# A two-layer mixed-attention backbone step on one core: order of the first loads, of the join between the layers and of the last fixed expert step, with constant products in four waits of TensorE

### What is the reference?

```python
def _modulation(cvec, w, b):
    m = jax.nn.silu(cvec) @ w + b
    return tuple(t[:, None, :] for t in jnp.split(m, 6, axis=-1))
def _even_mixer(h, w_in, gate_b, ...):
    qa, ka, va, oa, ga, qkv_b, zb, bb, ab = _split(h @ w_in, EVEN_SPLIT_WIDTHS)
    ...
def _odd_qkv(h, w_qkv):
    q, k, v = _split((h @ w_qkv).astype(jnp.float32), (HC * HD, KVH * HD, KVH * HD))
def _hier_moe(h, w_grp, b_grp, w_er, b_er, w_gate, w_up, w_down):
    ...                                   # top group, then its top 2 experts: gates[t, e]
    a = jnp.einsum('td,edf->tef', t, w_gate)
    u = jnp.einsum('td,edf->tef', t, w_up)
    hid = jax.nn.silu(a) * u * gates[:, :, None]
    y = jnp.einsum('tef,efd->td', hid, w_down)
# per layer l: h = x * (1 + scale) + shift with scale, shift from _modulation
# x = layer_norm(ALPHA * x + gate * mixer(h)); the same again around _hier_moe
```

### Which lines change?

- First loads: of the 19 constant tiles only 5 come first, the other 14 (64 KB each) go behind the first modulation row, on another queue; `iotas` and `masks` go behind X. Most transposes of X stand before the last piece of the modulation row; ScalarE's reads of them still follow that row. The gate columns are accumulated in four groups of 32 output partitions instead of one, and a product with a constant adds the groups.
- Last fixed expert step, both layers: on VectorE `hidden` (a copy that the down product waits for) stands ahead of `rows_out` of the expert before.
- Join: one modulation piece of layer 1 comes before everything; the `qkv` load is cut in two, one half behind the first four reads of the experts' rows; transposes and normalisation go by `rows_ahead`.
- `keep_running`: products of constants that nothing reads, 5 ahead of `rank`, 11 ahead of `tok`, 6 ahead of the first expert's transposes (in both layers) and 10 at the join.

```diff
@@ -37,6 +37,7 @@
 N_CONST = 19
+FIRST_CONST = 5
@@ -110,7 +111,7 @@
             "out0": {1: (1, 0, 0), 3: (1, 0, 1), 5: (1, 0, 2), 7: (1, 0, 3)},
-            "qkv2": {0: (1, 1, 0), 2: (1, 1, 1), 4: (1, 1, 2)}, "qkv0": {1: (1, 1, 3), 3: (1, 2, 0)},
+            "join": {0: (1, 1, 0)}, "qkv2": {1: (1, 1, 1), 3: (1, 1, 2)}, "qkv0": {1: (1, 1, 3), 3: (1, 2, 0)},
@@ -136,6 +137,11 @@
+def rows_ahead(t):
+    return ((0,), (1, 2), (3,), (4,), ())[t]
@@ -147,7 +153,7 @@
-    out += [(("qkv", 2), 1), (("qkv", 0), 2)] + mod("qkv2", 0) + [(("qkv", 1), 0)] + mod("qkv0", 1) + mod("qkv1", 1)[0:1] + mod("qkv1", 2)[1:]
+    out += mod("join", 0) + [(("qkv", 2), 1)] + mod("qkv2", 0)[0:1] + [(("qkv", 0), 2)] + mod("qkv2", 0)[1:] + [(("qkv", 1), 0)] + mod("qkv0", 1) + mod("qkv1", 1)[0:1] + mod("qkv1", 2)[1:]
@@ -203,8 +209,9 @@
+    u += unit_fills("join", 0)
     u += [x for n in (2, 0, 1) for t in range(TILES)
-          for x in (hT(1, range(2) if t == 0 else range(t + 1, min(t + 2, TILES))) if n == 2 else [])
+          for x in (hT(1, rows_ahead(t)) if n == 2 else [])
@@ -221,6 +228,8 @@
             at = 0
+        if e == ("open", 1, 1):
+            at = BANKS - 1
@@ -310,7 +319,7 @@
         GAIN = SLOTS[:, 1, 4608:5632].rearrange("p (g c) -> p g c", g=2)
-        GATEST = Z[0:32, 7680:7680 + T]
+        GATEST = Z[:, 7680:7680 + T]
@@ -658,7 +667,7 @@
                 return 2 if item[0] == "in" else 4
-            return 3 if item[0] == "moe" else 2 if item[0] == "mod" and item[3] == 0 else 1
+            return 3 if item[0] == "moe" else 2 if item[0] == "qkv" or item[0] == "mod" and item[3] == 0 else 1
@@ -718,7 +727,7 @@
         def _(sp):
-            def load(item):
+            def load(item, halves=range(2)):
@@ -736,7 +745,7 @@
                     sp.wait_ge(yb_var, TILES)
-                elif n > PIECES:
+                elif n > PIECES and 0 in halves:
@@ -765,7 +774,9 @@
                     w = ins["w_qkv_odd"][0].rearrange("(k p) n -> p k n", p=P)
-                    sp.dma_start(slot_cols(n, KT, 512), w[:, :, item[1] * 512:(item[1] + 1) * 512]).then_inc(a, 16)
+                    for h in halves:
+                        k = slice(4 * h, 4 * h + 4)
+                        sp.dma_start(slot_cols(n, KT, 512)[:, k], w[:, k, item[1] * 512:(item[1] + 1) * 512]).then_inc(a, 16)
@@ -857,21 +868,24 @@
-            def load_rows(l, count_):
+            def load_rows(l, count_, behind_two=None):
...
                         sp.dma_start(YT[c][:, t, :], yg_dram[a:a + P, :]).then_inc(y_loaded[t], 16)
+                    if t == 1 and behind_two is not None:
+                        behind_two()
...
             load(later[0])
-            load_rows(0, spread)
+            load(later[1], (0,))
+            load_rows(0, spread, lambda: load(later[1], (1,)))
             load_router(1)
-            for item in later[1:]:
+            for item in later[2:]:
@@ -910,7 +924,7 @@
             pool.memset(SD[:, 0], 0.0).then_inc(pool_const, 1)
-            pool.wait_ge(x_loaded, 32)
+            pool.wait_ge(x_loaded, 64)
@@ -921,6 +935,7 @@
                            allow_slow_non_contiguous=True).then_inc(lnt_loaded, 16)
+            pool.dma_start(CST[:, FIRST_CONST:N_CONST, :], ins["consts"][:, FIRST_CONST:N_CONST, :]).then_inc(gain_loaded, 16)
@@ -940,7 +955,7 @@
-            pool.wait_ge(gain_loaded, 32)
+            pool.wait_ge(gain_loaded, 48)
@@ -1131,14 +1146,14 @@
         def _(act):
-            act.dma_start(CST[:, :, :], ins["consts"]).then_inc(const_loaded, 16)
+            act.dma_start(CST[:, 0:FIRST_CONST, :], ins["consts"][:, 0:FIRST_CONST, :]).then_inc(const_loaded, 16)
...
             act.dma_start(convrow, ins["delta_conv_w"][0].rearrange("j (m p) -> (j m) p", p=P)).then_inc(const_loaded, 16)
-            act.dma_start(IOTA, ins["iotas"]).then_inc(const_loaded, 16)
-            act.dma_start(mask_in, ins["masks"]).then_inc(const_loaded, 16)
...
             act.dma_start(X[:, 1:TILES, :], ins["x_sample"][0].rearrange("(t p) n -> p t n", p=P)).then_inc(x_loaded, 16)
+            act.dma_start(IOTA, ins["iotas"]).then_inc(x_loaded, 16)
+            act.dma_start(mask_in, ins["masks"]).then_inc(x_loaded, 16)
@@ -1212,7 +1227,7 @@
                 b = take(("gatesT", h))
-                act.activation(GATEST[:, 320 * h:320 * h + 320], b[0:32, 0:320], ACT.Copy).then_inc(unit_out, 1)
+                act.activation(GATEST[:, 320 * h:320 * h + 320], b[:, 0:320], ACT.Copy).then_inc(unit_out, 1)
@@ -1495,9 +1510,12 @@
                     if n == 2:
-                        for a in (range(2) if t == 0 else range(t + 1, min(t + 2, TILES))):
+                        if t == 0:
+                            scale_rows(0, 0)
+                        for a in rows_ahead(t):
+                            modulate(1, a)
+                        for a in rows_ahead(t + 1) if t + 1 < TILES else ():
                             scale_rows(0, a)
-                            modulate(1, a)
@@ -1558,7 +1576,7 @@
-            dve.wait_ge(const_loaded, 96)
+            dve.wait_ge(x_loaded, 64)
@@ -1689,7 +1707,7 @@
             dve.wait_ge(rstd_ready, 1)
-            dve.wait_ge(gain_loaded, 32)
+            dve.wait_ge(gain_loaded, 48)
@@ -2075,8 +2093,8 @@
                 gated_values(i, i % 3)
+                hidden(i, i % 3)
                 rows_out(i - 1, (i - 1) % 3, (i - 1) // 3)
-                hidden(i, i % 3)
@@ -2205,7 +2223,7 @@
-            pe.wait_ge(const_loaded, 96)
+            pe.wait_ge(const_loaded, 64)
@@ -2228,14 +2246,14 @@
-            def mod_columns(l):
+            def mod_columns(l, finished=1):
...
                     i = pe.transpose(b[:, q * P:(q + 1) * P], MSUM[:, g % 2, q * P:(q + 1) * P], ident)
-                i.then_inc(unit_done, 1)
+                i.then_inc(unit_done, finished)
@@ -2244,12 +2262,15 @@
+            def row_transposes(l, t, g):
+                b = begin(("hT", l, t, g))
+                for q in range(4):
+                    i = pe.transpose(b[:, q * P:(q + 1) * P], X[:, t, (4 * g + q) * P:(4 * g + q + 1) * P], ident)
+                return i
...
                 for g in range(2):
-                    b = begin(("hT", l, t, g))
-                    for q in range(4):
-                        i = pe.transpose(b[:, q * P:(q + 1) * P], X[:, t, (4 * g + q) * P:(4 * g + q + 1) * P], ident)
-                    i.then_inc(unit_done, 1)
+                    row_transposes(l, t, g).then_inc(unit_done, 1)
@@ -2287,29 +2308,40 @@
             out_of(("cT",))
-            for j in range(PIECES):
-                mod_piece(0, 0, j)
-            mod_columns(0)
-            pe.wait_ge(x_loaded, 32)
-            transposes_of_x(0, 0)
-            for k in range(KT):
+            def later_rows(k):
...
                     i = pe.transpose(b[:, (t - 1) * P:t * P], X[:, t, k * P:(k + 1) * P], ident)
-                i.then_inc(unit_done, 1)
-            out_of(("hTlat", KT - 1))
+                return i
+            for j in range(PIECES - 1):
+                mod_piece(0, 0, j)
+            pe.wait_ge(x_loaded, 64)
+            ahead = 4
+            for g in range(2):
+                row_transposes(0, 0, g)
+            for k in range(ahead):
+                later_rows(k)
+            mod_piece(0, 0, PIECES - 1)
+            mod_columns(0, 1 + 2 + ahead)
+            for k in range(ahead, KT):
+                later_rows(k).then_inc(unit_done, 1)
...
                 for k in range(KT):
-                    i = pe.matmul(b[0:32, 0:320], w[:, k, :], HT[:, k, 320 * h:320 * h + 320],
-                                  start=(k == 0), stop=(k == KT - 1))
+                    g = k % 4
+                    if h == 0:
+                        out_of(("hTlat", k))
+                    i = pe.matmul(b[32 * g:32 * g + 32, 0:320], w[:, k, :], HT[:, k, 320 * h:320 * h + 320],
+                                  start=(k < 4), stop=(k >= 4))
...
             for t in range(TILES):
-                i = pe.transpose(b[:, 32 * t:32 * t + 32], GATEST[:, t * P:(t + 1) * P], CST[0:32, C_ID, 0:32])
+                i = pe.matmul(b[:, 32 * t:32 * t + 32], GATEST[:, t * P:(t + 1) * P], STACK, start=True, stop=True)
@@ -2608,6 +2640,11 @@
+            def keep_running(b, n):
+                for _ in range(n):
+                    pe.matmul(b, ones, CST[:, 0:4, :].rearrange("p n c -> p (n c)"), start=True, stop=True)
@@ -2642,8 +2679,9 @@
+                b = begin(("rank", l))
+                keep_running(b, 5)
                 pe.wait_ge(chosen, 2 * l + 2)
-                b = begin(("rank", l))
@@ -2653,6 +2691,7 @@
                 b = begin(("tok", l))
+                keep_running(b, 11)
@@ -2701,6 +2740,7 @@
+                keep_running(PS[:, 0, :], 6)
@@ -2740,8 +2780,10 @@
+            fill("join", 0)
...
             pe.wait_ge(ye2_ready, ETILES)
+            keep_running(begin(("hT", 1, 0, 0)), 10)
```

### What did one profiled run look like?

How to read it: one execution, slowest core, us unless ns; L and a number is a source line. 1 busy time by engine, 2 the same in 40 slices (tenths; PEclk the granted TensorE clock), 3 DMA queues, 4 the chain that set the end, 5 groups by cost and what they waited for, 6 DMA issues and landing times. The chain is left out here.

```text
span 1696.5 us, 19388 instructions
## 1 busy us (share of the span) xinstructions
PE 1465.4 (86%) x6915; PEld 869.6 (51%) x6915; DVE 729.1 (43%) x1384; ACT 457.3 (27%) x1012; POOL 305.4 (18%) x457
## 2 busy tenths in 40 slices
PE   2899889999999997984999947998999966999970
PEld 0565574666588985442544423435665433444430
DVE  0101278227544456644432334123564873522228
ACT  0311211133354541121222213105665021222211
POOL 1100010000264432001433211000000002533210
PEclk8999989999999998996999978998999987999995
DMA  9342202341100014355899755545003053999844
GB/s 331 105 149 99 100 1 62 107 144 50 50 2 13 1 51 149 144 221 197 313 362 367 290 196 185 199 160 138 2 2 121 29 221 128 364 367 369 300 184 183
DMA packets 108240, 273.91 MB, mean 161 GB/s; under 512 B 19376, under 2 KB 21636, under 8 KB 101884
## 3 DMA queue, kind: packets, MB, share of 16 engines
q1 hardware_dynamic: 90956, 211.67, 35.2%
q0 software_dynamic: 15952, 56.93, 9.2%
q10 hardware_dynamic: 1248, 4.19, 0.7%
HBM read 244.65 MB, written 28.12 MB: 161 GB/s over the span
## 5 line engine op out<-in xcount | busy, mean ns | idle before, releaser
L2681 PE MATMUL PS<-SLOTS,Z 128*128 128x512 f32 x576 | 258.9, 603 | 4.2 <-ACT Z L1427 4.2
L2681 PEld LDWEIGHTS PS<-SLOTS,Z 128*128 128x128 f32 x576 | 108.9, 194 | 131.3 <-issue 131.3
L2260 PE MATMUL PS<-HT,SLOTS 128*128 128x320 f32 x640 | 174.9, 434 | 0.0
L2260 PEld LDWEIGHTS PS<-HT,SLOTS 128*128 128x128 f32 x640 | 120.8, 190 | 54.9 <-issue 5.7
L2700 PE MATMUL PS<-SLOTS,Z 128*128 128x512 f32 x288 | 131.6, 600 | 8.0 <-DVE Z L2048 8.0
L1033 POOL TENSOR_TENSOR SMALL<-SMALL 128x1 f32<-128x1 f32 x142 | 58.1, 409 | 291.0 <-DVE Z L2057 160.6
L2274 PE MATMUL PS<-SLOTS,HT 128*128 128x512 f32 x240 | 107.0, 606 | 1.8 <-DVE Z L1653 1.1
L2751 PE MATMUL PS<-SLOTS,HT 128*128 128x512 f32 x240 | 106.3, 599 | 0.0
L2057 DVE TENSOR_TENSOR Z<-Z 128x1024 f32<-128x1024 f32 x36 | 44.1, 1225 | 137.8 <-ACT Z L1442 129.5
L2044 DVE TENSOR_TENSOR Z<-Z,PS 128x256 f32<-128x256 f32 x36 | 15.2, 421 | 171.1 <-ACT Z L1433 171.1
L2700 PEld LDWEIGHTS PS<-SLOTS,Z 128*128 128x128 f32 x288 | 52.8, 193 | 61.9 <-issue 55.0
(11 more groups left out here) (423 smaller groups left out, 2291.0 us busy)
## 6 DMA issues: line engine op xcount, KB each, us to landing
SLOTS<-in_w_mod SPq DMA_DIRECT2D x23, 2048.0 KB
SLOTS<-in_w_gate SPq DMA_DIRECT2D x36, 1024.0 KB
SLOTS<-in_w_up SPq DMA_DIRECT2D x36, 1024.0 KB
SLOTS<-in_w_down SPq DMA_DIRECT2D x36, 1024.0 KB
SLOTS<-in_w_in_even SPq DMA_DIRECT2D x8, 2048.0 KB
Z<-expert_rows SPq DMA_DIRECT2D x20, 512.0 KB, 9.6
SLOTS<-in_w_qkv_odd SPq DMA_DIRECT2D x3, 2048.0 KB
h_rows<-Z POOLq DMA_DIRECT2D x10, 512.0 KB, 10.9
```

Of the source, the lines that this page charges most:

```text
L2260: i = pe.matmul(b[:, 0:320], w[:, k, m * P:(m + 1) * P], HT[:, k, 320 * h:320 * h + 320], start=(k == 0), stop=(k == KT - 1))
L2681: x = pe.matmul(PS[:, 2 + u, :].rearrange("p (m c) -> p m c", m=2), XGT[:, u, k, :], w[:, :, k, :], start=(k == 0), stop=(k == KT - 1))
```

### How long did it take before?

| | |
|---|---|
| measured time | 1698.11 us, median of 3 (1697.77 to 1699.38) |
| profiled execution | 1698.38 us, span 1696.5 us, mean granted clock 0.935 |
| busy in the span | PE 1465.4 us (86%), DVE 729.1 (43%), ACT 457.3 (27%), POOL 305.4 (18%) |
| first instruction of TensorE | 20.71 us, behind the load of the masks |
| DMA in 0 to 20 and 20 to 40 us | busy 0.92 and full, 262 and 392 GB/s |
| last piece of the first modulation row | starts at 39.73 us, behind its load |
| first matmul of `qa` | 64.92 us |
| `rank` and `tok` of layer 0 (L2647, L2658) | 763.86 and 776.57 us |
| DMA in 820 to 920 us, within the experts of layer 0 | 361 to 375 GB/s, TensorE busy all the time |
| last expert product of layer 0, first transposes of layer 1 | ends 993.0 us, 1017.10 us |
| granted clock at 1010 to 1025 us | 0.50 |
| last matmul of the program | before 1650 us; VectorE's last normalisation follows |

### What was predicted before the run?

The prediction took TensorE (86% busy) as the bound, with gains where it waits or runs at the half clock. Start 8, join 10, last fixed step 4.8 and routing 7 made about 30 us, so 1668 us, range 1655 to 1684.

### Faster or slower?

Change in run time: -1.4%.

The changed kernel took **1673.68 us** (median of 4 runs, 1671.38 to 1677.98) against 1698.74 us before: ratio 0.9856, 95% interval 0.9835 to 0.9877, so 25.1 us less. The forecast was 1668 us, 1655 to 1684.

A forecast was written before the change was run, and what follows sets the result against it.

The forecast's parts named there:

- Start, forecast 8 us: Kernel's start: last modulation piece about 2.5 us earlier, gate columns the rest of 7 to 8 us less; about 8 us.
- The 2 us that a lower clock was to take back: Opening of `qa`: a lower clock there may take back 2 us of what the start gains.
- Last fixed step, forecast 4.8 us: Last fixed expert step: the down product no longer stands behind 2.5 us of VectorE; twice, 4.8 us.
- Join, forecast 10 us: Join: modulation piece fills the long wait, first product needs one tile instead of two; 9 to 12 us earlier, counted 10.
- Routing, forecast 7 us: Both routings: constant products fit into the waits, first expert's product and transposes run faster; about 3.5 us a layer, 7.
- this loss: Waits with constant products: part of the gain may go as they start at the half clock and overrun; no size.
- The strongest one named: Constant products overrun each wait by 3 to 6 us, join rows 3 us later, expert weights bind: about 1704 us; slower 0.02.
- The experts' transfers: Experts' weight loads: part of the gain may be lost to transfers that move 370 GB/s for 100 us.

### Why was the prediction right, and where its terms missed?

**The main cause** of the 25 us is the start, with about half of it. With the changes at the start alone the kernel took 1685.4 us against 1698.0, 12.6 us less. The new order of the last fixed expert step took that to 1680.3, the new order at the join to 1674.7, and the constant products to 1673.7, which is no difference. The forecast of 1668 us was right in its direction and in its range, and 5.7 us too low. Of its four terms two were too high, by 5.3 and 3.2 us, and one was 3.2 us too low. That the total came so near is in part luck, as the start gave more than was counted and covered part of what the routing did not give.

**Start, forecast 8 us, measured 11.2 in the trace.** The forecast had the load of the last modulation piece 2.5 us earlier and 7 to 8 us from the gate columns, by the pace of four groups of output partitions and with half of the work under ScalarE's reads. The piece started 1.5 us earlier in the profiled execution (38.25 against 39.73 us) and 2.3 to 2.5 in those of five other kernels with the same order of loads; with the old order put back the time did not change (1673.9 us). For the gate columns the size was right: from ScalarE's last read of the transposes to `qa` it was 11.4 us before (53.48 to 64.92) and 3.6 after (50.13 to 53.70), 7.9 us less. With one group of partitions put back, only 2.5 us of it came back in the trace, and the time (1675.1 us) moved by less than can be told; the other 5.4 us come with the early start, in which the products begin while ScalarE still reads, one column block at a time. This does not make the groups the smaller half: each hides what the other would save, and the groups without the early start were not run. Missed altogether was the clock: transposes of X now run ahead of the last piece, which took 1.92 us instead of 3.58. The 2 us that a lower clock was to take back at the opening of `qa` were not lost: its first records took 0.28 us each, as before.

**Last fixed step, forecast 4.8 us, measured 4.6 (3.0 and 1.6).** The forecast took the 2.5 us of VectorE's work ahead of the copy off the down product's wait, as 2.4 us in each layer. The wait fell by 1.57 us only, from 2.86 to 1.29, since ScalarE's release of the outputs then ended it; the other 1.45 us in layer 0 is the clock, which had fallen in the longer wait (5.12 us for the product, 3.67 after), and which the forecast did not count. The size was right by luck, then: a wait counted too long and a clock not counted.

**Join, forecast 10 us, measured 6.8.** The forecast put the modulation piece into the long wait, took VectorE's 5.3 us for a row block off the path, and let the first block come 2.5 us later for 1 MB more ahead of it. Idle time was filled so, and the larger transfer cost 2.3 us. Two things were left out. The row reads were also issued 2.4 us later relative to the last expert. Most of that, 1.9 us, is that the first load of the join waits longer: in the code the modulation piece goes into the slot of the last of the 25 expert steps, where the load before went into that of the 23rd, and TensorE's sequencer, which ends this wait in the trace, passes the skipped steps in order. No run tried another slot. And the ten constant products, forecast to fit, held TensorE for 3.1 us after the first row block was ready. The same stretch gave 5.8 us in the trace without constants, where the clock fell, and 8.2 us with seven.

**Routing, forecast 7 us, measured 1.7 (1.2 and 0.5): this step failed.** It counted what the clock gives back and took for granted that the constant products fit into their waits. The clock came as forecast: the first expert's product took 7.11 us instead of 10.10 and its transposes 1.11 instead of 1.95. But TensorE had waited 2.8 and 3.1 us around the `tok` product and its clock was at half again when the six products ahead of the first expert began; they took 7.25 us and ended 2.7 us after the transposes could have started. With no constant product at all the kernel took 1674.7 us, the same. Even the 1.2 us of layer 0 are within what this stretch does by itself: 55.2, 53.6, 52.7 and 55.3 us in four traces without constants, against 54.0. With three instead of six there and seven instead of ten at the join the kernel took 1666.3 us, and the routing gave 3.7 and 2.5 us, which is nearly the gain that the forecast had counted. The forecast named this loss as one to expect, and did not put it in the sum. The Trainium skill, in TensorE: Matmul & The Clock Gate, section "What's actually happening", says that "the default state is throttled, and activity releases the throttle"; the trace agrees: the granted clock stood at 0.50 over the first four of the 12 records behind the wait and at 1.00 later, which makes 0.60 us a record on average against 0.44.

**The ways to slower.** The strongest one named was that the constant products overrun each wait by 3 to 6 us, the rows at the join come 3 us later, and the experts' weights then bind. Part of it came. Two kinds of wait were overrun, by 2.7 to 3.1 us, and the rows came 4.7 us later behind the last expert; ahead of `rank` and `tok` the products fitted, with 1.5 and 2.8 us of wait left. The experts' transfers took nothing back: behind the changed routing an expert step still takes 11.47 us (799.88 to 811.35), as before (811.87 to 823.33 is 11.46).

### What carries over to other kernels?

Work that only keeps TensorE's clock up has to end before the wait does: count its length at the half clock, and read afterwards whether what follows started later; here three products instead of six ahead of the first expert, and seven instead of ten at the join, made the kernel 7 to 8 us faster than the full number did (1666.3 us against 1673.7), and the first expert's product stayed at 7.1 us. How long a fixed number takes is not fixed: the same three products took 4.61 us in layer 0 and 5.49 in layer 1. Look first for real work that can start under another engine's reads, block by block, and for real work to put into a wait (transposes ahead of a late load, a piece of weights at the join): the start and the join gave most of what was won here, 12.6 and 5.6 us. A copy that the matmul engine waits for goes ahead of any work whose result is needed a step later.

### What did the runs show that was not expected?

**The same wait costs the clock in one run and not in another.** The down product of the old last step, 8 records behind a wait of 2.86 us, took 3.70 us in layer 1 and 5.12 us in layer 0 of the kernel before, and with the start alone 5.40 us and 6.70 us. Timelines of TensorE, the kernel before and the start alone:

```profile
975.47 5.12 PE L2700 MATMUL PS<-SLOTS,Z 128*128 128x512 f32 x8 [2.86 <-DVE Z L2048]
...
1604.00 3.70 PE L2700 MATMUL PS<-SLOTS,Z 128*128 128x512 f32 x8 [2.86 <-DVE Z L2048]
```

```profile
1592.68 6.70 PE L2730 MATMUL PS<-SLOTS,Z 128*128 128x512 f32 x8 [2.86 <-DVE Z L2059]
```

That is up to 3.0 us for the same wait of the same product; what decides it no run shows. The runs of the start alone lay 8.5 us apart, those of the kernel with fewer constants 0.8 us; that such losses make up the spread is a guess, as only one run of each has a trace.

**Four groups of 32 output partitions ran fully side by side.** The second half of the gate columns, 8 products, came 1.07 us behind the first in four groups and 4.31 us in one, a factor of 4.0. The Trainium skill, in TensorE: Matmul & The Clock Gate, section "Why this matters for your kernels", tells of outputs at different groups of 32 partitions that overlap, with a factor of 2.38 for three; the runs agree on the overlap, with their own factor for four groups of f32.
